# Where a finished attention block leaves PSUM in layer 0, and how the second layer's projections, its bias corners and its weight loads are placed

**Trace summary.** One profiled execution on the slowest core, in us unless ns is written; L12 is line 12 of the kernel. 1 busy time (PEld: TensorE's weight loads), 2 busy tenths in 40 slices (PEclk: granted clock), 3 DMA queues, 4 the chain that ended last, 5 costly groups with the idle time before them and its releaser, 6 DMA issues.

```text
span 1991.0 us, 43061 instructions; the slowest of 8 cores (1971.2 to 1991.0 us)
## 1 busy us (share of the span) xinstructions
PE 1845.9 (93%) x14748; PEld 949.6 (48%) x14888; DVE 826.7 (42%) x1912; ACT 774.4 (39%) x1085; POOL 715.1 (36%) x1325
## 2 busy tenths in 40 slices
PE   4799999999789999999999988997889999999997
PEld 2455555555444444444444455554434444444443
DVE  4766676666553111211134335555463121211134
ACT  5566666556353111111233335666543111121232
POOL 5755565655325223233343010111024323243342
PEclk9999999999899999999999999999799999999999
DMA  9856776785666406252272364545443303022012
GB/s 242 136 104 106 125 123 111 119 122 98 117 93 119 85 1 90 38 78 49 30 119 53 81 104 82 101 86 97 128 114 63 69 1 79 7 43 43 1 75 106
DMA packets 224947, 171.01 MB, mean 86 GB/s; under 512 B 156672, under 2 KB 198816, under 8 KB 222496
## 3 DMA queue, kind: packets, MB, share of 16 engines
q0 software_dynamic: 21984, 82.19, 25.5%
q1 hardware_dynamic: 200304, 77.15, 19.5%
q10 hardware_dynamic: 2448, 8.91, 1.5%
HBM read 176.42 MB, written 38.30 MB: 108 GB/s over the span
## 4 chain that ended last, share of the span: by engine, by line
PE 79%; DVE 6%; DMA 6%; issue 5%; POOL 2%; ACT 1%; SPq 1%; DVEq 0%; POOLq 0%; ACTq 0%
PE ps L1405 23%; PE pf L1387 12%; PE po L1387 12%; PE po L1321 6%; PE pf L1247 6%; PE ps L1284 3%; PE pf L1454 3%; PE pf L1461 2%; PE pf L1450 2%; PE pf L1255 2%; PE ps L1498 2%; PE po L1532 2%; DMA B<-on 2%; PE po L1429 1%; PE pf L1429 1%
## 5 line engine op out<-in xcount | busy, mean ns | idle before, releaser
L1002 DVE TENSOR_TENSOR h<-ps,h 128x1024 f32<-128x1024 f32 x136 | 166.6, 1225 | 730.9 <-PE ps L1405 730.9
L1150 ACT ACTIVATE pt<-ps 128x1024 bf16<-128x1024 f32 (+2 forms) x312 | 299.5, 963 | 196.4 <-PE ps L1284 128.0
L1169 ACT ACTIVATE rl<-po 128x512 f32<-128x512 f32 (+1 forms) x160 | 84.9, 533 | 490.4 <-PE po L1387 483.9
L1247 PE MATMUL pf<-wqkv,A 128*128 128x384 bf16 x1088 | 230.6, 329 | 8.8 <-DVE kv L901 5.1
L747 POOL TENSOR_TENSOR h1a<-rl 128x512 bf16<-128x512 f32 (+1 forms) x160 | 147.5, 924 | 252.2 <-ACT rl L1169 250.3
L747 POOL TENSOR_TENSOR h1b<-rl 128x512 bf16<-128x512 f32 (+1 forms) x160 | 145.1, 910 | 253.4 <-ACT rl L1169 252.4
L1321 PE MATMUL po<-vx,pt 128*128 128x129 bf16 x2176 | 175.8, 223 | 20.1 <-DVE oc L911 19.3
L1216 ACT ACTIVATE pt<-ps 128x768 bf16<-128x768 f32 (+2 forms) x184 | 154.1, 866 | 94.4 <-DVE ps L1035 44.1
L1321 PEld LDWEIGHTS po<-vx,pt 128*128 128x128 bf16 x2176 | 126.7, 98 | 72.5 <-issue 66.8
L1169 ACT ACTIVATE rl<-pf 128x512 f32<-128x512 f32 (+1 forms) x160 | 85.4, 534 | 153.5 <-PE pf L1387 137.5
L1106 ACT ACTIVATE jk<-h 128x1024 bf16<-128x1024 f32 x68 | 71.9, 1057 | 156.7 <-DVE h L1002 92.9
(11 more groups left out here) (141 smaller groups left out, 2555.3 us busy)
## 6 DMA issues: line engine op xcount, KB each, us to landing
akv<-kv SPq DMA_DIRECT2D x136, 128.0 KB, 3.9
y<-ys SPq DMA_DIRECT2D x17, 512.0 KB, 2.6
cv<-cavx POOLq DMA_DIRECT2D x32, 260.0 KB, 6.3
ck<-cakt POOLq DMA_DIRECT2D x32, 256.0 KB, 5.4
w1b<-w_ff POOLq DMA_DIRECT2D x4, 2048.0 KB, 14.6
w2b<-w_ff POOLq DMA_DIRECT2D x4, 2048.0 KB, 15.0
h<-x ACTq DMA_DIRECT2D x13, 512.0 KB, 15.7
wqkv<-w_a_qkv POOLq DMA_DIRECT2D x16, 384.0 KB, 7.0
```

Of the source, the lines that this page charges most:

```text
L1002: e.tensor_tensor(h[:, t, :], PS[k % 2][:].rearrange("p a n -> p (a n)"), h[:, t, :], ALU.add).then_inc(*hadd_done[l].up())
L1150: e.activation(out=PT[g % 3][:, :, 0:n], in_=PS[g % 2][:, :, 0:n], func=AF.Exp, scale=0.125).then_inc(*exp_done.up())
L1169: e.activation(out=RL[fc % 2][:, 0:n], in_=ring4(k)[:, 0:n], func=AF.Relu).then_inc(*relu_done[l].up())
L1247: ins = e.matmul(PF[:, q % 2, 0:384], A[:, kc, t * 128:(t + 1) * 128], W[u % 2][:, kc, :], start=(kc == 0), stop=(kc == 7))
```

**Old kernel.**

- profiled execution: 1992.57 us
- span of its slowest core (of 1971.2 to 1991.0 us): 1991.0 us
- TensorE matmuls busy: 1845.9 us, 93%
- VectorE busy: 826.7 us, 42%
- ScalarE busy: 774.4 us, 39%
- GpSimd busy: 715.1 us, 36%
- granted TensorE clock, mean by core: 0.98 to 0.987

**Reference program.**

```python
# layer 0 (differential attention, 8 heads of 2 x 64)
q, k, v = split(rmsnorm(h, g_attn[0]) @ w_a_qkv[0], 3); q, k = rope(q), rope(k)
p = softmax(mask(q @ k.T / 8))            # one for each of the two 64-wide parts
o = (p[:, :, 0] - lam * p[:, :, 1]) @ v   # past keys; the running streams add 1024 cached rows
h = h + (rmsnorm(o, a_subln) * (1 - lam0)) @ w_a_o[0]
h = h + square(relu(rmsnorm(h, g_mlp[0]) @ w_ff1[0])) @ w_ff2[0]
# layer 1 (band attention, 16 heads of 64, one shared K/V)
k, v = split(rmsnorm(h, g_kv) @ w_kv, 2); q = rmsnorm(h, g_attn[1]) @ w_b_q[0]
p = softmax(q @ k.T / 8 + bias[head, clip(relative distance)])   # own chunk of 64 + 8 before
h = h + (p @ v) @ w_b_o[0]
h = h + square(relu(rmsnorm(h, g_mlp[1]) @ w_ff1[1])) @ w_ff2[1]
y = rmsnorm(h, g_final)
```

**Patch.**

- Layer 0: the copy of a finished block from `po` to `oc` moves from VectorE (at step + 1 after its last values) to ScalarE, where it stands at two steps after the block's last step, ahead of that step's exponential. The other work on the block stays on VectorE.
- Layer 1: the K and V projections are no longer grouped by head. Each item gets a last step (for the block that first reads it), and the items are laid out by these in an even spread over the steps, as far as six steps into the last head; TensorE waits at each block for the items that this block needs, where it waited at each head for all of them.
- `vst` gets four buffers for two. The masked corners of the next bias table are filled by VectorE 18 steps after a head pair's start, where it was 5 (the table itself is loaded as before).
- `wo1` moves to region R1 and is loaded in eight pieces, four in head 6 and four in head 7; the MLP's first weights `w1a1` move to R3 and are loaded in eight pieces from step 11 of head 7 on; `h1` of layer 1 and the output staging `ys` change places with them.

```diff
@@ -198,41 +198,55 @@
     order7 = [b["j"] for b in blocks if b["u"] == 7]
     tiles = [t for j in order7 for t in ([2 * j, 2 * j + 1] if j < 8 else [16])]
 
+    def begins(u, j):
+        b = of[u, j]
+        return b["at"] - sum(1 for st in steps if st["n"] == b["n"]) + 1
+
     items = [("K", 0, b) for b in range(4)] + [("V", 0, t) for t in range(16)] + [("K", 0, 4), ("V", 0, 16)]
-    by_head = [len(items)]
-    for u in range(7):
-        keys = [("K", u + 1, b) for b in range(5)]
-        v = u // 2 + 1
-        if v < 4:
-            items += keys + [("V", v, t) for t in range(9)] if u % 2 == 0 else [("V", v, t) for t in range(9, 17)] + keys
-        else:
-            items += keys
-        by_head.append(len(items))
-    nf = 8 * len(items)
-    items += [("O", t, h) for t in tiles for h in range(2)]
+    limit = {}
+    for u in range(1, 8):
+        for b in range(5):
+            limit["K", u, b] = min(begins(u, j) for j in ([x for x in range(8) if x >= 2 * b] + [8] if b < 4 else [8])) - 7
+    for v in range(1, 4):
+        for t in range(17):
+            limit["V", v, t] = min(begins(2 * v, j) for j in range(9) if j >= t // 2) - 5
+    free = {it: head_at[it[1] - 1] if it[0] == "K" else head_at[2 * it[1] - 2] + 1 for it in limit}
 
     def price(item):
         kind, a, b = item
         return dict(K=0.215 if b < 4 else 0.06, V=0.11, O=0.215)[kind]
 
 
-    mark = {}
-    units = [price(items[m // 8]) for m in range(8 * len(items))]
-    for u in range(7):
-        lo, hi = 8 * by_head[u], 8 * by_head[u + 1]
-        gs = list(range(head_at[u], head_at[u + 1]))
-        soft = len(gs) - (3 if u < 6 else 8)
-        whole = sum(units[lo:hi])
-        m, spent = lo, 0.0
-        for k, g in enumerate(gs):
-            want = whole * min(1.0, (k + 1) / soft)
-            while m < hi and spent < want - 1e-9:
-                spent += units[m]
-                m += 1
-            mark[g] = m
+    mark, left = {}, sorted(limit, key=lambda it: (limit[it], it[0], it[2]))
+    soft, cum, hull = head_at[7] + 6, 0.0, [(-1, 0.0)]
+    for it in left:
+        cum += 8 * price(it)
+        while len(hull) > 1 and (hull[-1][1] - hull[-2][1]) * (limit[it] - hull[-2][0]) <= (cum - hull[-2][1]) * (hull[-1][0] - hull[-2][0]):
+            hull.pop()
+        hull.append((limit[it], cum))
+    hull.append((count, cum))
+    m, spent = 8 * len(items), 0.0
+    for g in range(soft):
+        k = next(i for i in range(1, len(hull)) if hull[i][0] >= g)
+        want = hull[k - 1][1] + (hull[k][1] - hull[k - 1][1]) * (g - hull[k - 1][0]) / (hull[k][0] - hull[k - 1][0])
+        while True:
+            if m == 8 * len(items):
+                can = [it for it in left if free[it] <= g]
+                if not can:
+                    break
+                items.append(can[0])
+                left.remove(can[0])
+            if spent >= want - 1e-9 and limit[items[-1]] > g:
+                break
+            spent += price(items[-1])
+            m += 1
+        mark[g] = m
+    assert not left and m == 8 * len(items)
+    nf = m
+    items += [("O", t, h) for t in tiles for h in range(2)]
     ready = {pos: of[7, t // 2]["at"] + 5 for pos, t in enumerate(tiles)}
     m = 0
-    for g in range(head_at[7], count):
+    for g in range(soft, count):
         can = 16 * sum(1 for pos in range(NT) if ready[pos] <= g)
         m = min(can, m + 7, 240 - HELD)
         mark[g] = nf + m
...
-        Wo = [at("wo0", R1_AT, [128, 8, D], BF16), at("wo1", R3_AT, [128, 8, D], BF16)]
+        Wo = [at("wo0", R1_AT, [128, 8, D], BF16), at("wo1", R1_AT, [128, 8, D], BF16)]
         Wq = at("wq1", R0_AT, [128, 8, D], BF16)
-        W1 = [[at("w1a%d" % l, (R0_AT, R1_AT)[l], [128, 8, D], BF16), at("w1b%d" % l, B_AT, [128, 8, D], BF16)] for l in range(2)]
+        W1 = [[at("w1a%d" % l, (R0_AT, R3_AT)[l], [128, 8, D], BF16), at("w1b%d" % l, B_AT, [128, 8, D], BF16)] for l in range(2)]
         W2 = [[at("w2a%d" % l, (R3_AT, R0_AT)[l], [128, 8, D], BF16), at("w2b%d" % l, B_AT + 16384, [128, 8, D], BF16)] for l in range(2)]
-        H1 = [[at("h1%s%d" % ("ab"[i], l), (R1_AT, R3_AT)[l] + 8192 * i, [128, 8, 512], BF16) for i in range(2)] for l in range(2)]
-        YS = [at("ys%d" % i, R1_AT + 4096 * i, [128, D], F32) for i in range(4)]
+        H1 = [[at("h1%s%d" % ("ab"[i], l), R1_AT + 8192 * i, [128, 8, 512], BF16) for i in range(2)] for l in range(2)]
+        YS = [at("ys%d" % i, R3_AT + 4096 * i, [128, D], F32) for i in range(4)]
 
 
...
-        VST = [at("vst%d" % i, R3_AT + 14848 + 1024 * i, [128, 256], F32) for i in range(2)]
+        VST = [at("vst%d" % i, (R3_AT + 14848, R3_AT + 15872, R2_AT + 8256, R2_AT + 9280)[i], [128, 256], F32) for i in range(4)]
...
-                    if q + 1 == L1["first_o"]:
-
-                        e.wait_ge(item1_done.sem, item1_done.at(q + 1))
-                        e.wait_ge(bk_out.sem, bk_out.at(8))
-                        for i in range(2):
-                            e.wait_ge(bv_out[i].sem, bv_out[i].at(10))
-                        e.wait_ge(kc_done.sem, kc_done.at(16))
-                        e.wait_ge(vc_done.sem, vc_done.at(20))
-                        e.wait_ge(w16_out[0].sem, w16_out[0].at(1))
-                        e.dma_start(out=Wo[1][:], in_=wo16_d).then_inc(*wo_in[1].up())
                 for k in L1["norms"][g]:
                     rescale(3 * NT + k)
                 for u in range(7):
                     if g == L1["cache_done"][u] + 1:
                         load_cache1(u + 1)
-                if g == L1["head_at"][7] + 10:
-
-                    e.wait_ge(pv1_done.sem, pv1_done.at(L1["head_at"][7] + 8))
+                if g == L1["head_at"][6] + 2:
+                    e.wait_ge(pv1_done.sem, pv1_done.at(L1["head_at"][6]))
+                    e.wait_ge(w16_out[0].sem, w16_out[0].at(1))
+                if L1["head_at"][6] + 2 <= g < L1["head_at"][6] + 6:
+                    kc = g - L1["head_at"][6] - 2
+                    e.dma_start(out=Wo[1][:, kc, :], in_=wo16_d[:, kc, :]).then_inc(*wo_in[1].up())
+                if g == L1["head_at"][7] + 1:
+                    e.wait_ge(pv1_done.sem, pv1_done.at(L1["head_at"][7]))
                     e.wait_ge(bias_done.sem, bias_done.at(biased[L1["head_at"][7]]))
+                if L1["head_at"][7] + 1 <= g < L1["head_at"][7] + 5:
+                    kc = g - L1["head_at"][7] + 3
+                    e.dma_start(out=Wo[1][:, kc, :], in_=wo16_d[:, kc, :]).then_inc(*wo_in[1].up())
+                if g == L1["head_at"][7] + 11:
+                    e.wait_ge(item1_done.sem, item1_done.at(L1["first_o"]))
+                    e.wait_ge(bk_out.sem, bk_out.at(8))
+                    for i in range(4):
+                        e.wait_ge(bv_out[i].sem, bv_out[i].at(5))
+                    e.wait_ge(kc_done.sem, kc_done.at(16))
+                    e.wait_ge(vc_done.sem, vc_done.at(20))
                     e.wait_ge(w16_out[1].sem, w16_out[1].at(1))
-                    e.dma_start(out=W1[1][0][:], in_=w1a16_d).then_inc(*w1_in[0].up())
+                if L1["head_at"][7] + 11 <= g < L1["head_at"][7] + 19:
+                    kc = g - L1["head_at"][7] - 11
+                    e.dma_start(out=W1[1][0][:, kc, :], in_=w1a16_d[:, kc, :]).then_inc(*w1_in[0].up())
...
@@ -905,10 +929,6 @@
                 b = L0["blocks"][n]
                 m = 2 if b["j"] < 8 else 1
                 of, s8 = OF[n % 2], S8[n % 3]
-                e.wait_ge(pv_done.sem, pv_done.at(b["at"] + 1))
-                if n:
-                    e.wait_ge(sums_out.sem, sums_out.at(n))
-                e.tensor_copy(OC[:, 0:m, :], PO[:, 0:m, 0:258]).then_inc(*po_out.up())
                 e.wait_ge(po_out.sem, po_out.at(n + 1))
...
@@ -1063,10 +1083,10 @@
                                   src.rearrange("p (a x d) -> p a x d", a=2, x=2)).then_inc(*vev_done.up())
                 else:
                     w = 5 * v + t - 12
-                    if w >= 2:
-                        e.wait_ge(bv_out[w % 2].sem, bv_out[w % 2].at(w // 2))
-                        e.wait_ge(vc_done.sem, vc_done.at(w - 1))
-                    e.tensor_copy(VST[w % 2][:], src).then_inc(*vev_done.up())
+                    if w >= 4:
+                        e.wait_ge(bv_out[w % 4].sem, bv_out[w % 4].at(w // 4))
+                        e.wait_ge(vc_done.sem, vc_done.at(w - 3))
+                    e.tensor_copy(VST[w % 4][:], src).then_inc(*vev_done.up())
 
             e.wait_ge(ones1_done.sem, ones1_done.at(2))
             for g in range(-LEAD1, L1["end"]):
@@ -1087,8 +1107,8 @@
                         bias(1)
                 elif g + 2 < L1["count"]:
                     bias(g + 2)
-                if g - 5 in L1["head_at"][1:7]:
-                    bias_corners(L1["head_at"].index(g - 5) + 1)
+                if g - 18 in L1["head_at"][1:7]:
+                    bias_corners(L1["head_at"].index(g - 18) + 1)
                 for k in L1["norms"][g - 1]:
```

(58 more changed lines are left out.)

**Forecast.** The prediction took TensorE, busy 93% of the span, as the bound. It summed 1991 - 14 - 14 = 1963 us undisturbed, and forecast 1967 us because the median of few runs had lain 10 us higher; range 1948 to 1992 us.

**After the run.** New time over old: 0.9899, so faster.

The changed kernel takes 1979.55 us (median of 15 runs, 1972.98 to 2265.15) for 2028.15 us of the kernel before (median of 14, 1990.7 to 2262.8). Both medians hold runs in which the cores of a die had a lower clock and took some per cent longer; every ratio, median and mean from here on leaves such runs out. So counted, the ratio is 0.9899, 95% interval 0.987 to 0.9928. That is 20 us of 1996.6 us, the median of the kernel before in the runs made beside the first four experiments (1989 to 2009). The profiled execution took 1982.24 us, its slowest core 1980.7 us. By its mean over cores it is the slowest of 14 (1969.8 us, where their mean is 1965.4), so its stages together read some 4 us too long.

What follows compares the result with a forecast made beforehand.

Steps and rivals of the forecast that it cites:

- TensorE's wait for the copy: Layer 0: of TensorE's 19.3 us wait for VectorE's copy of finished blocks, 13 to 18 us come back.
- A charge of 3 us: Layer 0: exponentials start later by the wait for values and a copy, mostly hidden; costs 3 us.
- The feared way to a slower kernel: Layer 0: ScalarE late for next scores at 72 blocks, 0.7 us each, 50 us, giving 2013 us; chance of slower 0.04.
- the projections' wait for VectorE: Layer 0: 1 to 3 of the 5.1 us come back, as VectorE loses 72 copies.
- the predicted 14: Layer 0: net gain of 14 us from the moved copy, after the 3 us charge.
- The layer-1 step: Layer 1: net gain of 14 us, 6 from value staging and 8 from waits for exponentials.
- waits for value staging: Layer 1: four staging buffers and later deadlines take 6 of TensorE's 8.3 us.
- waits for exponentials: Layer 1: the even spread moves projections into thin head ends and the last head, taking 8 of TensorE's 20.7 us.
- the weight loads, priced at nothing: Layer 1: the weight loads, like the corners, were expected to change the time by nothing.
- the 28 us forecast: Both attentions: total gain of 28 us, 14 in layer 0 and 14 in layer 1.
- The starting point: Whole kernel: 1991 us, from which the gains were subtracted to reach 1963 us for an undisturbed run.

Runs made afterwards that it cites:

- the first four experiments: Layer-0 part alone in the kernel before (0.9948); changed kernel with: layer-0 copy back on VectorE (0.9949), old layer-1 projection placement (0.9935), four finished-block buffers (0.9839).

**Why the prediction had the direction right and the size wrong.**

The prediction forecast a gain of 28 us, 14 in each layer, and a likeliest time of 1967 us in a range of 1948 to 1992; measured were 20 us and 1979.55 us. The side was right and the time lies in the range; the size was wrong. The main cause of the measured gain is twofold: ScalarE's copy of finished blocks out of PSUM, put into the kernel before by itself, gave 10.4 us (ratio 0.9948, 0.9916 to 0.998), and the layer-1 part by itself gave 10.2 us (0.9949, 0.9913 to 0.9984). The step that failed is the layer-1 one: it counted TensorE's waits for staged values and for exponentials as won, and left out a wait of VectorE for the buffers of finished blocks, which the change itself lengthened from 7.7 to 19.8 us.

- **TensorE's wait for the copy, 13 to 18 us of 19.3 back: right.** The mean over cores went from 20.4 to 2.7 us. A copy took VectorE 0.690 us (median) while TensorE waited up to 3.6 us for it, so it was late for what stood ahead of it; ScalarE, idle at those places, takes it nearly as soon as the values end, and in 0.601 us.
- **A charge of 3 us for exponentials that start later: too much, on the safe side.** TensorE waits 0.3 us for exponentials in all of layer 0, with scores two steps ahead. The feared way to a slower kernel (0.7 us at each of 72 blocks) did not come.
- **1 to 3 us back from the projections' wait for VectorE: wrong sign.** VectorE lost 72 copies, yet this wait rose from 5.1 to 8.0 us. It goes with the copy: with the copy alone moved it is 7.5 us, with the layer-1 part alone 5.3. Why is open. VectorE's values copy waits longer for the store of an earlier tile of new keys and values to free its buffer (2.9 us in all before, 5.9 after), though the stores land no later (medians of 4.2 us before and 4.1 after, means over cores). And VectorE now stands idle for ScalarE's copy, 75.4 us in all, where it stood 45.7 us for the values ahead of its own copy. Neither was tried by itself.
- **Not in the sum: the output weights of layer 0.** Their last two pieces can only be issued when the last projected tile has been read, in both kernels some 1 us before TensorE wants them (on the slowest cores at 515.0 for 516.0 us before and at 506.2 for 507.5 us after), so their landing is bare wait. It went from 6.5 to 9.9 us. With the item above, 6.3 of the 17.7 us were given back; the stage itself went from 541.6 to 530.1 us, 11.5 for the predicted 14. The Trainium skill, page "DMA: Bandwidth & Descriptors", section "Issuing engines are not separate DMA queues", says that transfers started by different engines run on the same 16 DMA engines and interleave. The trace agrees as far as it goes: the weight pieces, issued by GpSimd while stores and transposes of SyncE are under way, took a median of 9.5 us to land after the change for 7.4 before on the slowest cores, and 7.9 for 6.6 in the mean over all cores.
- **The layer-1 step failed in its terms.** It took 6 us back from 8.3 us of waits for value staging and 8 us from 20.7 us of waits for exponentials. In the mean over cores of the profiles the first went from 7.8 to 5.4 us and the second from 20.7 to 18.3, 2.4 us each; TensorE's wait for VectorE's other values copy rose from 0.7 to 2.4 us; and the weight loads, priced at nothing, brought a wait of 3.2 us for the output weights `wo1`. What the prediction missed is a wait that was small before, so the kernel before does not show what it would cost: the finished blocks of layer 1 go through three buffers, each freed by a transposed store. At a head's start those blocks are one, two and three steps long, so three buffers span only a few steps, and SyncE issues the load of the next bias table there. Before, the projections put 0.6 to 0.9 us of other matmuls into each of these first steps (by the plan's own prices for a matmul; in the last two heads less); the even spread leaves 0.4 to 0.7, and VectorE reaches the fourth block before the first one's store has landed. Its wait went from a mean of 7.7 to 19.8 us, in pieces of up to 7.1 us; behind that piece the bias, the exponential and TensorE (5.6 us) were late.
- **Shown by taking it away.** With a fourth buffer the changed kernel stands 32 us under the kernel before (0.9839, 0.9819 to 0.986); with three buffers and the table loaded nine steps later 30 us (0.9851, 0.9814 to 0.9888). The same fourth buffer in the kernel before is worth nothing (1.0015, 0.9988 to 1.0042). So in layer 1 a wait that the change itself made took back some 12 us. The same page of the Trainium skill, section "Two DMAs through the same engine are not ordered", says that descriptors within one queue of a DMA engine start in order; the trace agrees, as the transposes issued behind the table's two loads took medians of 10.1 to 12.7 us to land at three heads' starts, those just ahead of the loads 2.6 to 3.7, and those behind the moved load 2.3 to 4.8.
- **That the two parts then reach the 28 us forecast is in part luck.** Take the kernel with the fourth buffer against the kernel before, in layer 1: the waits for value staging gave 5.4 us of the 6 forecast (7.8 to 2.4), but those for exponentials only 4.3 of 8 (20.7 to 16.4), and the wait for `wo1` cost 3.5 us that was priced at nothing. What made up for it was not in the sum: TensorE's matmuls themselves were busy 5.6 us less (287.7 to 282.1), as the mean granted clock of the stage rose from 0.94 to 0.97 when the waits went.
- **The even spread is likely still worth having.** With the old placement and all else of the change the kernel took 0.9935 of the time before (0.9912 to 0.9958). That is 7.5 us above the changed kernel by the mean over cores, close to the 8 us priced for it, but 3.7 us by medians, and the intervals of the two ratios overlap, so its size is not settled. By the same means over cores the rest of the layer-1 change (staging buffers, late corners, weights in pieces) brought no gain beside the layer-0 part alone (1972.9 for 1970.2 us). What the late corners alone are worth was not tried. They do leave room for the late load of the table, which the original place at step 5 would not.
- **The starting point was 5 us low.** The sum began from 1991 us, one run; the median of the kernel before, counted as for the ratios, is 1996.6 us.

**What to carry to other kernels.**

Ask of each wait that a faster stage removes which ring of buffers or which load is next in line, and count a ring in time, not in entries: three buffers over blocks of one, two and three steps are fewer microseconds than over long ones. Place a large load where nothing with a deadline follows it in its queue; here moving it nine steps was worth about 10 us. A copy out of PSUM belongs on the engine that is idle when the values end, here even the one that also has the exponentials; scores ran two steps ahead, and nothing shorter was tried. And count what a wait is worth at the clock too: a stage that loses its waits can also run its matmuls at a higher granted clock.

**What the runs showed of the hardware that was not expected.**

A wait of 5.6 us cost TensorE more than itself: the eight matmuls behind it took 0.62 us for the 0.43 of the same eight before it, and the granted clock of that 20 us stretch was 0.83 of full speed, a mix of its two levels (1.2 and 2.4 GHz), where the 40 us before it had 1.00. It fell while TensorE stood: in steps of 4 us from 1208 us on it was 0.93, 0.50 (TensorE begins again at 1212.84), 0.71 and 1.00. Over the layer-1 attention the mean granted clock was 0.94 before, 0.96 after the change and 0.97 with the fourth buffer, and the same matmuls were busy 287.7, 285.1 and 282.1 us. ScalarE moved a 128x516 f32 block from PSUM to SBUF in 0.601 us, VectorE in 0.690.
